# Differential attention: the sign change of the position bias on diagonal tiles, as a product on VectorE in place of identity matmuls on TensorE

## The chip, the cores and the metric

The kernel runs on all 8 cores of one Trainium2 chip, one batch element on each core, with the same program and the same weights. The time is that of the device in microseconds (us), for the slowest core. Before the change it is 1839.29 us (median of 3 runs, 1838.84 to 1840.04).

The engines are named as in the profile: PE is TensorE (matrix products into PSUM), DVE is VectorE, ACT is ScalarE (functions such as the exponential), POOL is GpSimd. Each takes its own instructions in the order in which the program has them, and they wait for each other by semaphores.

## What is computed

One layer of an encoder over 2048 tokens of width 1024: a half feed-forward step, three token mixers side by side (neighbourhood attention, differential attention, attention into 256 memory tokens), gates, an output projection and a second half feed-forward step. The change touches the differential attention alone:

```
alibi = -slopes * |qpos - kpos|                       # one slope per head: 1/4, 1/16, 1/64, 1/256
p1 = softmax(q1 @ k1.T * dk**-0.5 + alibi)            # 4 heads, dk = 64
p2 = softmax(q2 @ k2.T * dk**-0.5 + alibi)
out = (p1 - lam * p2) @ v                             # dv = 128
out = rmsnorm(out, diff_subln) * (1 - lam_init)
```

Keys before a query take the bias -s(q-k), keys behind it -s(k-q). The two differ in sign, and only in a tile of 128 keys by 128 queries on the diagonal do both occur.

## The kernel before

Differential attention is the third of the mixers and works through 16 **blocks**: block 4h+n is head h with the queries 512n to 512n+511. A block has 16 **units**, one for each tile of 128 keys (kt), so there are 256 units U. A unit has three steps.

- **Scores** (`scores(U)`, PE). For each of the two maps, one matmul gives 128 keys by 512 queries in one half of a PSUM pair (`pairs[U % 2]`). The position bias rides along: four further rows of the key and query operands hold it, and the query operand exists twice, `ql` for keys before the queries and `qr` for keys behind them (line 1181). Where the key tile lies inside the block's own queries (kt // 4 == n, 4 of the 16 units, the **diagonal units**), the queries left of column c = 128 (kt % 4) take `qr` (line 1185), the rest `ql` (line 1186), and the 128 columns from c on, where both signs occur, get a correction: a matmul with the identity adds `corr` = -2s max(k-q, 0) to the scores in PSUM (line 1187).
- **Exponential** (ACT, line 1274). One instruction over 128 x 1024 writes `dE[U % 3]` in bfloat16.
- **Values** (`values(U)`, PE, line 1197). Eight matmuls of 129 columns, with `dE` as the stationary operand, add to the sums in three PSUM banks. Column 129 is the softmax's sum.

PE goes by a loop over U: wait for the exponential of U, scores(U + 2), values(U), then a piece of projection work (`jobs(U)`). So scores run two units ahead. The projection work fills the loop: the next block's queries (the q job, line 1132: 4 matmuls in unit 0, 2 each in units 1 and 2), the next head's keys (the k job, line 1136, units 5 to 8) and values (the v job, line 1141, units 10 to 13), and in unit 15 four transposes of the block finished before (the T job, line 1235). Blocks 12 to 15, the last head, have no k and no v job. All these jobs share one PSUM bank, and each waits until DVE has taken the one before out of it.

DVE's order is written out by hand in `dve_df`, block by block: `raw` copies the three banks of the block before (line 1308; the next block's first values wait for it), `free_q` takes out the q job (lines 1294 and 1301), `block_end` normalises the block before (lines 1312 to 1323), `free_k` (lines 1284 and 1285), `normed` (line 1327, which waits for two small ACT functions that ACT runs after the exponential of unit 10), `free_v` (line 1288) and `free_t` (line 1333).

Of the kernel before, what the change touches and what calls it, by code (L numbers as in the profile page):

```python
# [9 lines left out]
ALU = mybir.AluOpType  # L10
# [22 lines left out]
                          "qp", "q", "s", "exp", "pv", "rc", "on", "ot", "oT")]  # L33
    + [f"a_{k}" for k in ("one", "job", "free", "tab", "s", "exp", "f", "pv", "rc", "on", "qf")]
    + [f"d_{k}" for k in ("zero", "one", "con", "aug0", "aug1", "job", "free", "qr", "s", "exp", "acc", "raw", "rc", "w",
                          "ms", "ln", "rs", "wn", "oT")]
    + [f"g_{k}" for k in ("yp", "gp", "sig", "y", "m")]
    + ["lam", "lamx", "wo_p", "wo_x"]
)
# [103 lines left out]
def build_nc():  # L143
# [46 lines left out]
    def bk(i):  # L190
        if 3 <= i <= 6:
            return pairs[(i - 3) // 2][:, 512 * ((i - 3) % 2):512 * ((i - 3) % 2) + 512]
        return last_bank[:, :] if i == 7 else banks[i][:, :]
# [79 lines left out]
    with contextlib.ExitStack() as es:  # L273
# [856 lines left out]
        def pe_df(e):  # L1130
# [34 lines left out]
            def scores(U):  # L1165
                blk, kt = U // 16, U % 16
                h, n, jj = blk // 4, blk % 4, kt % 4
                if kt == 0:
                    e.wait_ge(sm["d_qr"], blk + 1)
                    if n == 0:  # L1170
                        e.wait_ge(sm[f"d_aug{h % 2}"], 32 * (h // 2 + 1))
                        if h:
                            e.wait_ge(sm["d_free"], JOB["k", blk - 1] + 1)
                if U == 0:
                    e.wait_ge(sm["d_con"], 144)
                for m in range(2):
                    ps = pairs[U % 2][:, 512 * m:512 * m + 512]
                    kk = dk[h % 2][m][:, kt * 128:(kt + 1) * 128]
                    ql, qr = dq[blk % 2][m]
                    if kt // 4 != n:  # L1180
                        ins = e.matmul(ps, lhsT=kk, rhs=ql if kt // 4 < n else qr, start=True, stop=True)  # L1181
                    else:
                        c = 128 * jj
                        if jj:
                            e.matmul(ps[:, 0:c], lhsT=kk, rhs=qr[:, 0:c], start=True, stop=True)
                        e.matmul(ps[:, c:512], lhsT=kk, rhs=ql[:, c:512], start=True, stop=False)
                        ins = e.matmul(ps[:, c:c + 128], lhsT=identb[:], rhs=corr[:, h, :], start=False, stop=True)
                ins.then_inc(sm["d_s"], 1)

            def values(U):  # L1190
                blk, kt = U // 16, U % 16
                h = blk // 4
                if kt == 0 and blk % 4 == 0 and h:
                    e.wait_ge(sm["d_free"], JOB["v", blk - 1] + 1)
                for a in range(8):
                    j, m = a // 2, a % 2
                    ins = e.matmul(banks[a // 3][:, (a % 3) * 129:(a % 3) * 129 + 129],  # L1197
                                   lhsT=dE[U % 3][:, m * 512 + j * 128:m * 512 + j * 128 + 128],
                                   rhs=dv[h % 2][:, kt, 0:129], start=(kt == 0 and a % 3 == 0), stop=(kt == NT - 1),
                                   skip_group_check=True)  # L1200
                    if kt == 0 and a % 3 == 0 and blk:
                        ins._wait_ge(sm["d_raw"], 3 * (blk - 1) + a // 3 + 1)
                    if kt == NT - 1 and (a % 3 == 2 or a == 7):
                        ins.then_inc(sm["d_acc"], 1)
# [60 lines left out]
        def act_df(e):  # L1265
            def block_end(blk):
                e.activation(out=dln, in_=dms, func=AF.Ln, scale=1.0 / 128, bias=epsb[:, 0:1]
                             )._wait_ge(sm["d_ms"], blk).then_inc(sm["d_ln"], 1)
                e.activation(out=drs, in_=dln, func=AF.Exp, scale=-0.5)._wait_ge(sm["d_ln"], blk
                                                                                 ).then_inc(sm["d_rs"], 1)  # L1270

            for U in range(256):
                blk, kt = U // 16, U % 16
                e.activation(out=dE[U % 3], in_=pairs[U % 2][:, :], func=AF.Exp,  # L1274
                             bias=-SLOPES[blk // 4] * 512.0 * abs(kt // 4 - blk % 4)
                             )._wait_ge(sm["d_s"], U + 1).then_inc(sm["d_exp"], 1)
                if blk and kt == 10:
                    block_end(blk)
            block_end(16)

        def dve_df(e):
            def free_k(bank, h, n, job):
                c = slice(n * 512, (n + 1) * 512)
                e.tensor_copy(out=dk[h % 2][0][0:64, c], in_=bank[0:64, :])._wait_ge(sm["d_job"], job + 1)
                e.tensor_copy(out=dk[h % 2][1][64:128, c], in_=bank[64:128, :]).then_inc(sm["d_free"], 1)
# [5 lines left out]
            def free_q(bank, blk, job):  # L1291
                for m in range(2):
                    r = slice(64 * m, 64 * m + 64)
                    ins = e.tensor_scalar(out=dq[blk % 2][m][0][r, :], in0=bank[r, :], scalar1=0.125, scalar2=None,
                                          op0=ALU.mult)
                    if m == 0:
                        ins._wait_ge(sm["d_job"], job + 1)
                ins.then_inc(sm["d_free"], 1)
                for m in range(2):
                    r = slice(64 * m, 64 * m + 64)  # L1300
                    ins = e.tensor_copy(out=dq[blk % 2][m][1][r, :], in_=dq[blk % 2][m][0][r, :]
                                        )._wait_ge(sm["d_free"], job + 1)
                ins.then_inc(sm["d_qr"], 1)

            def raw(blk):
                for b in range(3):
                    c = slice(387 * b, min(387 * b + 387, 1032))
                    e.tensor_copy(out=dAf[:, c], in_=banks[b][:, 0:c.stop - c.start]  # L1308
                                  )._wait_ge(sm["d_acc"], 3 * (blk - 1) + b + 1).then_inc(sm["d_raw"], 1)

            def block_end(blk):
                e.reciprocal(out=drc, in_=dA[:, :, :, 128])._wait_ge(sm["d_raw"], 3 * blk).then_inc(sm["d_rc"], 1)
                e.tensor_scalar(out=drc[:, :, 1], in0=drc[:, :, 1], scalar1=nlam, scalar2=None, op0=ALU.mult
                                )._wait_ge(sm["d_rc"], 2 * blk - 1).then_inc(sm["d_rc"], 1)
                for m in range(2):
                    e.tensor_tensor(out=dA[:, :, m, 0:128], in0=dA[:, :, m, 0:128],
                                    in1=drc[:, :, m].unsqueeze(2).to_broadcast([128, 4, 128]), op=ALU.mult
                                    )._wait_ge(sm["d_rc"], 2 * blk).then_inc(sm["d_w"], 1)
                e.tensor_tensor(out=dA[:, :, 0, 0:128], in0=dA[:, :, 0, 0:128], in1=dA[:, :, 1, 0:128], op=ALU.add
                                )._wait_ge(sm["d_w"], 4 * blk - 2).then_inc(sm["d_w"], 1)  # L1320
                e.tensor_tensor(out=dsq, in0=dA[:, :, 0, 0:128], in1=dA[:, :, 0, 0:128], op=ALU.mult
                                )._wait_ge(sm["d_w"], 4 * blk - 1).then_inc(sm["d_w"], 1)
                e.reduce_sum(out=dms, in_=dsq, axis=mybir.AxisListType.X
                             )._wait_ge(sm["d_w"], 4 * blk).then_inc(sm["d_ms"], 1)

            def normed(blk):
                e.tensor_tensor(out=wn.rearrange("p (j c) -> p j c", j=4), in0=dA[:, :, 0, 0:128],
                                in1=drs.unsqueeze(2).to_broadcast([128, 4, 128]), op=ALU.mult
                                )._wait_ge(sm["d_rs"], blk).then_inc(sm["d_wn"], 1)
# [16 lines left out]
                free_v(bk(FIRST[4 + g]), 0, g, 4 + g)  # L1346
            e.wait_ge(sm["d_one"], 3)
            free_q(bk(FIRST[8]), 0, 8)
            for blk in range(16):
                if blk:  # L1350
                    raw(blk)
                if blk < 15:
                    free_q(bk(7), blk + 1, JOB["q", blk])
                if blk:
                    block_end(blk)
                if blk < 12:
                    free_k(bk(7), blk // 4 + 1, blk % 4, JOB["k", blk])
                if blk:
                    normed(blk)
                if blk < 12:  # L1360
                    free_v(bk(7), blk // 4 + 1, blk % 4, JOB["v", blk])
                if blk:
                    free_t(blk)
            raw(16)
# [199 lines left out]
```

## Time and profile before

| | |
|---|---|
| median of the runs | 1839.29 us |
| the profiled execution | 1838.65 us |
| its span, first to last instruction, slowest core | 1837.1 us (the cores lie between 1832.3 and 1837.1) |
| PE busy | 97% of the span |
| DVE busy, ACT busy | 43%, 39% |
| mean granted TensorE clock | 0.996 of full |

The page of the profile cuts the span into 40 slices and gives each engine's busy tenths in each. Differential attention lies between 881 and 1224 us; its block loop starts with the scores of unit 0 at 899.9 us. The matmuls' ends are modelled, so the starts are the better measure: from one start to the next is what a matmul costs in a row of matmuls.

### The profile page before, as it was taken

The page shows a single profiled execution, that of the slowest core. Times are in us where ns is not written, and L with a number is a line of the kernel's source. Part 1 is how long each engine was busy: PE and PEld are TensorE (multiplying, and loading weights), DVE is VectorE, ACT ScalarE, POOL GpSimd, SP SyncE. Part 2 cuts the span into 40 slices and gives each one's busy share as a digit, 9 for nine tenths or more (in the row PEclk, how much of TensorE's full clock was granted, in tenths as well). Part 3 has the DMA queues.
Part 4 walks back from the last instruction along what each step waited for, and adds up shares of the span by engine and source line. Part 5 has one row for each costly group of instructions (what it writes and reads, how often), then busy time and mean ns, then how long its engine had stood idle before and what let it go on. Part 6 is the DMA issues. An engine that isn't in the chain of part 4 may idle for free.

```text
span 1837.1 us, 29117 instructions; the slowest of 8 cores (1832.3 to 1837.1 us)
## 1 busy us (share of the span) xinstructions
PE 1786.2 (97%) x11814; PEld 927.3 (50%) x11814; DVE 794.4 (43%) x1321; ACT 716.4 (39%) x998; POOL 137.4 (7%) x164
## 2 busy tenths in 40 slices
PE   7999999999999999999999999999999999999997
PEld 4444444444554455544577777654454444444443
DVE  3243332422743256655444544545552333314228
ACT  5610111021843266642387887852461101110125
POOL 1010000000011110025000000002100100000000
PEclk9999999999999999999999999999999999999999
DMA  9570413413042333055010101016620704134004
GB/s 176 141 92 1 56 25 46 58 23 35 12 53 24 46 36 53 2 52 49 9 19 2 19 2 19 2 11 85 72 41 7 92 0 52 29 47 58 1 1 184
DMA packets 128720, 79.53 MB, mean 43 GB/s; under 512 B 68880, under 2 KB 116400, under 8 KB 128592
## 3 DMA queue, kind: packets, MB, share of 16 engines
q0 software_dynamic: 123184, 59.03, 26.6%
q1 hardware_dynamic: 5408, 18.64, 3.1%
q8 instruction: 99, 1.62, 0.4%
q14 instruction: 29, 0.24, 0.0%
HBM read 128.28 MB, written 8.39 MB: 74 GB/s over the span
## 4 chain that ended last, share of the span: by engine, by line
PE 91%; ACT 4%; DVE 2%; DMA 1%; issue 1%; POOL 0%; DVEq 0%; SPq 0%; ACTq 0%; POOLq 0%
PE P L494 17%; PE B L440 16%; PE P L770 9%; PE P L456 8%; PE B L456 8%; PE B L1197 5%; PE B L781 4%; PE P L1181 4%; PE B L919 3%; PE P L1401 2%; ACT R L1274 2%; PE B L915 2%; PE B L1132 2%; PE B L655 2%; PE B L952 1%; PE B L1141 1%
## 5 line engine op out<-in xcount | busy, mean ns | idle before, releaser
L507 ACT ACTIVATE R<-B 128x512 f32<-128x512 f32 x176 | 105.0, 597 | 699.0 <-PE B L440 698.9
L440 PE MATMUL B<-hT,R 128*128 128x512 bf16 x1408 | 332.3, 379 | 2.5 <-DMA R<-ffn_w_gate 1.6
L494 PE MATMUL P<-R 128*128 128x512 bf16 x1408 | 313.0, 379 | 1.1 <-DVE xs L547 0.3
L1274 ACT ACTIVATE R<-P 128x1024 bf16<-128x1024 f32 x256 | 253.5, 1023 | 74.6 <-PE P L1181 38.1
L547 DVE SCALAR_TENSOR_TENSOR xs<-P,xs 128x512 f32<-128x512 f32 x256 | 176.8, 691 | 112.9 <-PE P L494 112.2
L440 PEld LDWEIGHTS B<-hT,R 128*128 128x128 bf16 x1408 | 137.1, 98 | 167.7 <-issue 4.4
L494 PEld LDWEIGHTS P<-R 128*128 128x128 bf16 x1408 | 132.1, 97 | 175.5 <-issue 28.9
L770 PE MATMUL P<-hT,R 128*128 128x512 bf16 x768 | 182.5, 382 | 0.0
L531 DVE TENSOR_TENSOR R<-B,R 128x512 bf16<-128x512 f32 x88 | 60.8, 691 | 245.4 <-PE B L456 238.0
L456 PE MATMUL B<-hT,R 128*128 128x512 bf16 x704 | 166.3, 379 | 0.1
L456 PE MATMUL P<-hT,R 128*128 128x512 bf16 x704 | 166.3, 379 | 0.0
L531 DVE TENSOR_TENSOR R<-P,R 128x512 bf16<-128x512 f32 x88 | 60.8, 691 | 236.4 <-PE P L456 224.3
L1197 PEld LDWEIGHTS B<-R 128*128 128x128 bf16 x2048 | 134.4, 98 | 52.1 <-DVE R L1308 1.6
L1197 PE MATMUL B<-R 128*128 128x129 bf16 x2048 | 158.9, 220 | 1.0 <-DVE R L1308 0.6
L799 ACT ACTIVATE R<-P,par 128x512 f32<-128x512 f32 x96 | 65.8, 687 | 184.1 <-DVE R L807 176.4
L807 DVE TENSOR_TENSOR R<-B,R 128x512 f32<-128x512 f32 (+1 forms) x96 | 66.3, 691 | 129.2 <-PE B L781 129.2
L770 PEld LDWEIGHTS P<-hT,R 128*128 128x128 bf16 x768 | 75.6, 99 | 91.7 <-issue 3.2
L1181 PE MATMUL P<-R 128*128 128x512 bf16 x384 | 114.1, 379 | 0.9 <-ACT R L1274 0.9
L456 PEld LDWEIGHTS B<-hT,R 128*128 128x128 bf16 x704 | 68.8, 98 | 83.4 <-issue 0.6
L456 PEld LDWEIGHTS P<-hT,R 128*128 128x128 bf16 x704 | 68.8, 98 | 82.6
L781 PE MATMUL B<-R 128*128 128x512 bf16 x384 | 98.4, 381 | 2.2 <-DVE R L1333 0.8
L993 ACT ACTIVATE R<-P 128x1024 bf16<-128x1024 f32 (+1 forms) x80 | 77.8, 980 | 46.1 <-PE P L934 46.1
(165 smaller groups left out, 1696.7 us busy)
## 6 DMA issues: line engine op xcount, KB each, us to landing
R<-ffn_w_gate POOLq DMA_DIRECT2D x22, 512.0 KB, 8.9
R<-ffn_w_up POOLq DMA_DIRECT2D x22, 512.0 KB, 11.5
R<-ffn_w_down POOLq DMA_DIRECT2D x6, 1536.0 KB, 19.1
y<-R SPq DMA_DIRECT2D x16, 512.0 KB, 2.6
R<-w_in POOLq DMA_DIRECT2D x28, 256.0 KB, 6.7
xs<-x SPq DMA_DIRECT2D x12, 512.0 KB, 7.6
R<-w_gate POOLq DMA_DIRECT2D x24, 256.0 KB, 4.5
R<-nab POOLq DMA_DIRECT2D x4, 768.0 KB, 7.3
```

What stands on the lines that cost most here:

```text
L440: ins = e.matmul(bk(u % 2), lhsT=wgs[s][sl][:, k, cc * 128:(cc + 1) * 128], rhs=hT[:, k, n * 512:(n + 1) * 512], start=(k == 0), stop=(k = ...
L456: ins = e.matmul(bk(2 + u % 2), lhsT=wus[s][sl][:, k, cc * 128:(cc + 1) * 128], rhs=hT[:, k, n * 512:(n + 1) * 512], start=(k == 0), stop= ...
L494: ins = e.matmul(bk(4 + d % 2), lhsT=actT[:, c, t * 128:(t + 1) * 128], rhs=wds[gi % 2][:, c, j * 512:(j + 1) * 512], start=(c == 0), stop ...
L507: e.activation(out=sgs[u % 2], in_=bk(u % 2), func=AF.Silu)._wait_ge(sm[f"f{s}_gate"], u + 1).then_inc(sm[f"f{s}_silu"], 1)
L531: e.tensor_tensor(out=actT[:, cl, n * 512:(n + 1) * 512], in0=bk(2 + u % 2), in1=sgs[u % 2], op=ALU.mult)._wait_ge(sm[f"f{s}_up"], u + 1). ...
L547: e.scalar_tensor_tensor(out=xt, in0=bk(4 + d % 2), scalar=0.5, in1=xt, op0=ALU.mult, op1=ALU.add)._wait_ge(sm[f"f{s}_down"], d + 1).then_ ...
L770: ins = e.matmul(bk(3 + i % 3), lhsT=wgts[b][sl][:, k, :], rhs=hT[:, k, n * 512:(n + 1) * 512], start=(k == 0), stop=(k == KD - 1))
L781: ins = e.matmul(bk(i % 3), lhsT=wbrs[b][sl][:, k, :], rhs=oT[:, k, n * 512:(n + 1) * 512], start=(k == 0), stop=(k == 3))
L993: e.activation(out=naE[U % 4][:, :, 0:w], in_=pairs[U % 2][:, :].rearrange("p (h n) -> p h n", h=2)[:, :, 0:w], func=AF.Exp)._wait_ge(sm[" ...
L1181: ins = e.matmul(ps, lhsT=kk, rhs=ql if kt // 4 < n else qr, start=True, stop=True)
L1197: ins = e.matmul(banks[a // 3][:, (a % 3) * 129:(a % 3) * 129 + 129], lhsT=dE[U % 3][:, m * 512 + j * 128:m * 512 + j * 128 + 128], rhs=dv ...
L1274: e.activation(out=dE[U % 3], in_=pairs[U % 2][:, :], func=AF.Exp, bias=-SLOPES[blk // 4] * 512.0 * abs(kt // 4 - blk % 4))._wait_ge(sm["d ...
```

## The change

`corr` now goes through the exponential once, at the start (ACT, line 1274 of the new program), so it holds exp(-2s max(k-q, 0)). The identity matmuls of the diagonal units are gone. In their place `factor(blk, jj)`, one DVE instruction for each diagonal unit, multiplies the diagonal 128 columns of both maps in `dE` by it, after the exponential and before values(U), and values(U) waits for it (`d_f`). There are 64 of these products, and their place in DVE's order depends on n = blk % 4, since the diagonal units are 4n to 4n+3 of a block. The block end is split into pieces so that products can stand between them.

```
@@ scores
-                        e.matmul(ps[:, c:512], lhsT=kk, rhs=ql[:, c:512], start=True, stop=False)
-                        ins = e.matmul(ps[:, c:c + 128], lhsT=identb[:], rhs=corr[:, h, :], start=False, stop=True)
+                        ins = e.matmul(ps[:, c:512], lhsT=kk, rhs=ql[:, c:512], start=True, stop=True)
@@ values
+                if kt // 4 == blk % 4:
+                    e.wait_ge(sm["d_f"], 4 * blk + kt % 4 + 1)
@@ act_df
+            e.wait_ge(sm["d_con"], 144)
+            e.activation(out=corr, in_=corr, func=AF.Exp).then_inc(sm["d_tab"], 1)
@@ dve_df
+            def factor(blk, jj):
+                part = dE[(16 * blk + 4 * (blk % 4) + jj) % 3].rearrange("p (m n) -> p m n", m=2)[:, :, 128 * jj:128 * jj + 128]
+                e.wait_ge(sm["d_exp"], 16 * blk + 4 * (blk % 4) + jj + 1)
+                e.tensor_tensor(out=part, in0=part, in1=corr[:, blk // 4, :].unsqueeze(1).to_broadcast([128, 2, 128]),
+                                op=ALU.mult).then_inc(sm["d_f"], 1)
...
             for blk in range(16):
+                n = blk % 4
                 if blk:
                     raw(blk)
+                if n == 0:
+                    for jj in range(4):
+                        factor(blk, jj)
                 if blk < 15:
                     free_q(bk(7), blk + 1, JOB["q", blk])
-                if blk:
+                if n == 1:
+                    end_sums(blk)
+                    factor(blk, 0)
+                    end_map(blk, 0)
+                    factor(blk, 1)
+                    end_map(blk, 1)
+                    factor(blk, 2)
+                    end_add(blk)
+                    factor(blk, 3)
+                    end_square(blk)
+                elif blk:
                     block_end(blk)
+                if n == 2:
+                    factor(blk, 0)
+                    factor(blk, 1)
                 if blk < 12:
-                    free_k(bk(7), blk // 4 + 1, blk % 4, JOB["k", blk])
+                    free_k(bk(7), blk // 4 + 1, n, JOB["k", blk])
+                if n == 2:
+                    factor(blk, 2)
+                    factor(blk, 3)
                 if blk:
                     normed(blk)
+                if n == 3:
+                    factor(blk, 0)
+                    factor(blk, 1)
+                    factor(blk, 2)
                 if blk < 12:
-                    free_v(bk(7), blk // 4 + 1, blk % 4, JOB["v", blk])
+                    free_v(bk(7), blk // 4 + 1, n, JOB["v", blk])
+                if n == 3:
+                    factor(blk, 3)
                 if blk:
                     free_t(blk)
```

On DVE every block of the first three heads read alike before. From `free_q` to `free_v` (R and stat are the SBUF region and the small statistics, B the PSUM banks):

```order
L1294 TENSOR_SCALAR R<-B 64x512 x2
L1301 COPY R<-R 64x512 x2
L1312 RECIPROCAL stat<-R 128x8
L1313 TENSOR_SCALAR stat<-stat 128x4
L1316 TENSOR_TENSOR R<-R,stat 128x4x128 x2
L1319 TENSOR_TENSOR R<-R 128x4x128
L1321 TENSOR_TENSOR R<-R 128x512
L1323 TENSOR_REDUCE stat<-R 128x4
L1284 CAST R<-B 64x512
L1285 CAST R<-B 64x512
L1327 TENSOR_TENSOR R<-R,stat 128x512
```

In a block with n = 1 the same stretch now reads as follows; L1318 is the product, and the other lines are the old ones under new numbers (1294 is now 1297, 1301 is 1304, 1312 to 1323 are 1322 to 1338):

```order
L1297 TENSOR_SCALAR R<-B 64x512 x2
L1304 COPY R<-R 64x512 x2
L1322 RECIPROCAL stat<-R 128x8
L1323 TENSOR_SCALAR stat<-stat 128x4
L1318 TENSOR_TENSOR R<-R 128x2x128
L1327 TENSOR_TENSOR R<-R,stat 128x4x128
L1318 TENSOR_TENSOR R<-R 128x2x128
L1327 TENSOR_TENSOR R<-R,stat 128x4x128
L1318 TENSOR_TENSOR R<-R 128x2x128
L1332 TENSOR_TENSOR R<-R 128x4x128
L1318 TENSOR_TENSOR R<-R 128x2x128
L1336 TENSOR_TENSOR R<-R 128x512
```

The first product of the block, which unit 4's values wait for, stands behind `free_q` and the two small sums. In a block with n = 2 the same stretch and what follows it reads (1284 and 1285 are now 1287 and 1288):

```order
L1338 TENSOR_REDUCE stat<-R 128x4
L1318 TENSOR_TENSOR R<-R 128x2x128 x2
L1287 CAST R<-B 64x512
L1288 CAST R<-B 64x512
L1318 TENSOR_TENSOR R<-R 128x2x128 x2
L1349 TENSOR_TENSOR R<-R,stat 128x512
```

Two products stand behind the whole block end, and two behind `free_k`. With n = 0 four products stand between `raw` and `free_q`; with n = 3 three stand ahead of `free_v` and one behind it.

## Rows read from the trace of the kernel before

**Rows 1.** The page: busy us (share of the span) and instructions of each engine.

```profile
PE 1786.2 (97%) x11814; PEld 927.3 (50%) x11814; DVE 794.4 (43%) x1321; ACT 716.4 (39%) x998; POOL 137.4 (7%) x164
```

**Rows 2.** A window: us, busy us (count) of PE, PEld, DVE, ACT, POOL, clock, DMA.

```profile
1040.00:1060.00 20.00, 19.85 (x217) 13.97 (x215) 10.26 (x19) 16.21 (x18) 0.00 (x0) 1.00 0.01 2
```

**Rows 3.** Groups by line and shape, 895 to 1222 us: count, busy us, mean ns, idle before.

```profile
L1187 PE MATMUL P<-R,identb 128*128 128x128 bf16 x128 | 28.2, 220 | 0.0
```

**Rows 4.** Timeline, block 3, scores of a diagonal unit: start, us, engine, line, count, idle before.

```profile
980.49 0.33 PE L1185 MATMUL P<-R 128*128 128x384 bf16 x1
...
981.04 0.62 PE L1197 MATMUL B<-R 128*128 128x129 bf16 x8
981.24 1.02 ACT L1274 ACTIVATE R<-P 128x1024 bf16<-128x1024 f32 x1 [0.42 <-PE P L1187]
```

**Rows 5.** The same timeline, end of block 3 and start of block 4.

```profile
981.94 0.38 PE L1186 MATMUL P<-R 128*128 128x512 bf16 x1
982.14 0.69 DVE L1288 CAST R<-B 128x512 bf16<-128x512 f32 x1 [4.56 <-PE B L1141]
...
984.76 1.35 DVE L1308 COPY R<-B 128x387 f32<-128x387 f32 x3
...
985.78 0.68 PE L1197 MATMUL B<-R 128*128 128x129 bf16 x8
```

**Rows 6.** Timeline of block 7, n = 3; L1197 here is units 4, 8, 10.

```profile
1050.25 1.39 DVE L1294 TENSOR_SCALAR R<-B 64x512 bf16<-64x512 f32 x2 [3.02 <-PE B L1132]
...
1050.93 0.59 PE L1181 MATMUL P<-R 128*128 128x512 bf16 x2
1051.36 0.62 PE L1197 MATMUL B<-R 128*128 128x129 bf16 x8
...
1052.53 0.23 DVE L1313 TENSOR_SCALAR stat<-stat 128x4 f32<-128x4 f32 x1
...
1055.58 0.69 DVE L1323 TENSOR_REDUCE stat<-R 128x4 f32<-128x512 f32 x1
...
1056.23 0.62 PE L1197 MATMUL B<-R 128*128 128x129 bf16 x8
...
1058.01 0.69 DVE L1285 CAST R<-B 64x512 bf16<-64x512 f32 x1
...
1058.54 0.62 PE L1197 MATMUL B<-R 128*128 128x129 bf16 x8
```

**Rows 7.** Timeline of the last head: blocks 13 (three rows) and 14 (two).

```profile
1170.50 1.39 DVE L1294 TENSOR_SCALAR R<-B 64x512 bf16<-64x512 f32 x2 [3.13 <-PE B L1132]
...
1171.05 5.78 ACT L1274 ACTIVATE R<-P 128x1024 bf16<-128x1024 f32 x6 [0.41 <-PE P L1187]
...
1172.30 0.33 PE L1185 MATMUL P<-R 128*128 128x384 bf16 x1
...
1193.43 0.69 DVE L1323 TENSOR_REDUCE stat<-R 128x4 f32<-128x512 f32 x1
...
1194.71 7.65 ACT L1274 ACTIVATE R<-P 128x1024 bf16<-128x1024 f32 x8
```

**Rows 8.** Groups on DVE by shape, neighbourhood attention, 640 to 800 us.

```profile
L1040 DVE TENSOR_TENSOR R<-B,stat 128x256 bf16<-128x256 f32 x32 | 12.1, 419 | 0.0
...
L1027 DVE TENSOR_TENSOR R<-R 128x256 bf16<-128x256 bf16 x24 | 6.8, 284 | 0.0
```

**Rows 9.** Timeline, end of the last block: five exponentials, then the last unit's values.

```profile
1211.22 4.92 ACT L1274 ACTIVATE R<-P 128x1024 bf16<-128x1024 f32 x5
...
1216.28 0.61 PE L1197 MATMUL B<-R 128*128 128x129 bf16 x8 [0.30 <-ACT R L1274]
```

**Rows 10.** Two idle times of PE (in brackets), and a window as in rows 2.

```profile
648.28 1.89 PE L919 MATMUL B<-hT,R 128*128 128x512 bf16 x8 [1.56 <-ACT R L983]
...
899.89 0.38 PE L1186 MATMUL P<-R 128*128 128x512 bf16 x1 [2.42 <-DVE R L1301]
...
900.00:920.00 20.00, 19.34 (x190) 13.15 (x189) 3.33 (x6) 14.87 (x15) 0.00 (x0) 0.91 0.01 2
```

More of the change, by code:

```diff
@@ L35 @@
     + [f"d_{k}" for k in ("zero", "one", "con", "aug0", "aug1", "job", "free", "qr", "s", "exp", "acc", "raw", "rc", "w",
-                          "ms", "ln", "rs", "wn", "oT")]
+                          "ms", "ln", "rs", "wn", "oT", "tab", "f")]
     + [f"g_{k}" for k in ("yp", "gp", "sig", "y", "m")]
@@ L1309, in raw, with end_sums @@
                                   )._wait_ge(sm["d_acc"], 3 * (blk - 1) + b + 1).then_inc(sm["d_raw"], 1)
-            def block_end(blk):
+            def factor(blk, jj):
[3 more added lines that the diff above has]
+                                op=ALU.mult).then_inc(sm["d_f"], 1)
+            def end_sums(blk):
                 e.reciprocal(out=drc, in_=dA[:, :, :, 128])._wait_ge(sm["d_raw"], 3 * blk).then_inc(sm["d_rc"], 1)
@@ L1314, in block_end, with end_map, end_add, end_square @@
                                 )._wait_ge(sm["d_rc"], 2 * blk - 1).then_inc(sm["d_rc"], 1)
[L1315 to L1318, printed above, removed]
+            def end_map(blk, m):
+                e.tensor_tensor(out=dA[:, :, m, 0:128], in0=dA[:, :, m, 0:128],
+                                in1=drc[:, :, m].unsqueeze(2).to_broadcast([128, 4, 128]), op=ALU.mult
+                                )._wait_ge(sm["d_rc"], 2 * blk).then_inc(sm["d_w"], 1)
+            def end_add(blk):
                 e.tensor_tensor(out=dA[:, :, 0, 0:128], in0=dA[:, :, 0, 0:128], in1=dA[:, :, 1, 0:128], op=ALU.add
                                 )._wait_ge(sm["d_w"], 4 * blk - 2).then_inc(sm["d_w"], 1)
+            def end_square(blk):
                 e.tensor_tensor(out=dsq, in0=dA[:, :, 0, 0:128], in1=dA[:, :, 0, 0:128], op=ALU.mult
@@ L1324, in block_end @@
                              )._wait_ge(sm["d_w"], 4 * blk).then_inc(sm["d_ms"], 1)
+            def block_end(blk):
+                end_sums(blk)
[3 more added lines that the diff above has]
+                end_square(blk)
             def normed(blk):
@@ L1348, in dve_df @@
             free_q(bk(FIRST[8]), 0, 8)
+            e.wait_ge(sm["d_tab"], 1)
             for blk in range(16):
+                n = blk % 4
                 if blk:
                     raw(blk)
+                if n == 0:
+                    for jj in range(4):
+                        factor(blk, jj)
                 if blk < 15:
                     free_q(bk(7), blk + 1, JOB["q", blk])
-                if blk:
+                if n == 1:
+                    end_sums(blk)
+                    factor(blk, 0)
+                    end_map(blk, 0)
+                    factor(blk, 1)
+                    end_map(blk, 1)
+                    factor(blk, 2)
+                    end_add(blk)
+                    factor(blk, 3)
+                    end_square(blk)
+                elif blk:
                     block_end(blk)
+                if n == 2:
+                    factor(blk, 0)
+                    factor(blk, 1)
                 if blk < 12:
-                    free_k(bk(7), blk // 4 + 1, blk % 4, JOB["k", blk])
+                    free_k(bk(7), blk // 4 + 1, n, JOB["k", blk])
+                if n == 2:
+                    factor(blk, 2)
+                    factor(blk, 3)
                 if blk:
                     normed(blk)
+                if n == 3:
+                    factor(blk, 0)
+                    factor(blk, 1)
+                    factor(blk, 2)
                 if blk < 12:
-                    free_v(bk(7), blk // 4 + 1, blk % 4, JOB["v", blk])
+                    free_v(bk(7), blk // 4 + 1, n, JOB["v", blk])
+                if n == 3:
+                    factor(blk, 3)
                 if blk:
```

## The prediction

> **What bounds the kernel now.** I read the page first: PE is busy for 97% of the span, DVE for 43% [rows 1]. So the change takes work from the engine that is short and gives it to one that is half idle. Next come the windows over the block loop: in 20 us PE is busy 19.85, ACT 16.2, DVE 10.3, at a granted clock of 1.00 [rows 2]. This holds for blocks 0 to 11, where the projections of the next head fill PE: a microsecond that PE loses there is lost for good. In blocks 12 to 15 there are no such jobs. ACT's exponentials follow each other there at some 0.95 us (six in 5.78 [rows 7]: (5.78 - 1.02) / 5), and PE is only just faster.
>
> The groups by line give the size of what is removed, 128 identity matmuls [rows 3]. Their 220 ns is a latency; the price is read from starts. Last comes the timeline, since everything depends on whether a product is ready when PE wants its values, and DVE takes its instructions in order.
>
> **What goes.** In block 3 the scores of a diagonal unit take from 980.49 to 981.04, 0.55 us [rows 4]; those of a plain unit, with as many columns except the corrections, take from 1050.93 to 1051.36, 0.43 [rows 6]. Two corrections are 0.11 to 0.12; I take 0.11. There are 48 diagonal units in blocks 0 to 11. Blocks 4 and 8 do not gain from unit 2: its scores lie in a time in which PE waits anyway for the shared bank. Two units of block 12 have their scores issued inside block 11, and its unit 3 lies where ACT waits for PE. That makes 46 + 3 = 49 units, 49 x 0.11 = **-5.4 us**. In the last head the rest shortens only PE, which ACT bounds; block 15 may get 0.2 back by ACT running at its own pace, and I spend that at once: the last two units have no scores behind which a product could hide.
>
> **What one product costs.** The nearest row is the same form in neighbourhood attention, 128x256 in bfloat16 from SBUF: 284 ns. A product of the same size with one operand in float32 takes 419 [rows 8]. I take 0.28, as all operands are bfloat16, and keep 0.42 for the range. The Trainium skill, "VectorE: DVE Perf Modes", section "What auto-detection actually checks", says that a two-operand instruction does two elements a cycle if every tensor is 16-bit with step 1; the broadcast over the two maps leaves the innermost step at 1. By it the product takes the fast row's time, and by the slow row each product on the path adds 0.14.
>
> In 20 us DVE has some 10 us to spare, so 64 x 0.28 = 18 us of work over 320 us costs nothing as work. Releases add to it: 0.04 from the end of one DVE instruction to the start of one that waits, and from a release to the first values matmul 0.14 (the last exponential ends at 1211.22 + 4.92 = 1216.14, the values start at 1216.28 [rows 9]). If DVE is free, a product is ready 0.04 + 0.28 + 0.14 = 0.46 after its exponential, and PE has 0.43 of scores to issue in between, behind the same 0.14: hidden. The extra wait on PE, once satisfied, I take as free. What is not free is DVE's order.
>
> **Where the product stands too late.** The block of rows 6 is a good measure for all, since its units 0 to 9 have no corrections, as all units will have none.
>
> Blocks with n = 1 (1, 5, 9): the first product, for unit 4, stands behind `free_q`, which cannot start before the q job of unit 2 is done, and behind two small sums. Those end at 1052.53 + 0.23 = 1052.76. Product 1052.80 to 1053.08, values at 1053.22 in place of 1051.36: 1.86. The second product follows one 0.65 us piece of the block end and costs about 0.1 more; the others are in time, since with its k job a unit takes PE 1.3. Together 1.95, three times: **+5.9**. Queued behind the waiting PE instruction are the scores of unit 7, so ACT runs dry too and gives nothing back.
>
> Blocks with n = 2 (2, 6, 10): unit 8's product stands behind the whole block end, which ends at 1055.58 + 0.69 = 1056.27. Product to 1056.59, values at 1056.73 in place of 1056.23: 0.50. Unit 10's product stands behind `free_k`, which now starts 0.50 later and so ends at 1058.01 + 0.69 + 0.50 = 1059.20; product to 1059.52, values 1059.66, while PE would be there at 1058.54 - 0.11 + 0.50 = 1058.93: 0.73. Together 1.23, three times: **+3.7**.
>
> Blocks with n = 0 (4, 8, 12): unit 0's product stands behind the three copies of `raw`, which end at 984.76 + 1.35 = 986.11. Product to 986.43, values 986.57 in place of 985.78: 0.79. Block 0 has no `raw`. Three times: **+2.4**.
>
> Blocks with n = 3: `free_v` runs from 0.20 to 0.89 after the v job's end [rows 5], the product of unit 15 is ready for PE at 0.89 + 0.04 + 0.28 + 0.14 = 1.35, and PE comes there after scores, values, scores at 0.43 + 0.45 + 0.43 = 1.31. Next to nothing: **+0.1** in all.
>
> The last head: in block 13 `free_q` starts at 1170.50, less one correction 1170.39. From its start to the product's end is 1053.08 - 1050.25 = 2.83, so values start at 1173.36 and the scores of unit 7 at 1173.81, before at 1172.30: **+1.5**. In block 14 the block end ends at 1194.12, the product at 1194.44, values at 1194.58, unit 11's scores at 1195.03 and its exponential at 1195.66 (0.43 of scores, and 0.20 from their end to ACT's start [rows 4]), before 1194.71 [rows 7]: **+0.95**.
>
> The ACT exponential over `corr` falls into the time when ACT waits for the first scores, and costs nothing.
>
> **The sum.** 5.9 + 3.7 + 2.4 + 0.1 + 1.5 + 0.95 = 14.5 lost, 5.4 gained: +9.1. Some DVE instructions in the trace start up to 0.08 before the end of an independent one ahead of them, not 0.04 behind it; at the 14 late products that would be worth up to 1.3 back. I take half: +8.4. The profiled execution took 1838.65 (span 1837.1), which makes 1847.05; the median of the runs is 0.64 above that execution: **1847.7 us**. The change should make the kernel slower by 0.45%; 0.2% either way (3.7 us) is about what a measurement can tell from no change.
>
> **The rivals.**
>
> *The products are ready in time.* Then only the gain is left, 1839.3 - 5.4 = 1833.9, faster. For it: DVE is half idle, and n = 3 shows a place that works. It needs `free_q`, the block end and `free_k` to be done before their diagonal units, and the rows have them late by 1.4, 0.04 and 0.27 us even without the product. It decides in favour of faster once the losses fall under 5.4 of the 14.5, and blocks 1, 5 and 9 alone hold 5.9. Chance 0.04.
>
> *Only the longest wait shows.* If the waits of n = 0 and n = 2 are taken up elsewhere (in the wait for the bank at a block's start, say), n = 1 and block 13 are left: 5.9 + 1.5 - 5.4 = +2.0, 1841.3. Against it: that wait is counted from the end of unit 15, so a late block only moves it. Chance 0.10.
>
> *The slow product.* 0.14 more at 14 places, +2.0: 1849.7. Chance 0.12, by the slower row.
>
> *The clock falls.* After an idle time of 2.42 us PE's granted clock fell for a while: the window behind it has 0.91 granted, 20 x 0.09 = 1.8 us lost. After one of 1.56, eight matmuls of 512 columns took 1.89, as at the upper level [rows 10]. My four waits of n = 1 are 1.5 to 1.9 long, between those rows. Four falls from 2.4 to 1.2 GHz would add 4 x 1.8 = 7.2: 1854.9. Against it: mine are nearer to the shorter row, and stand in dense work. Chance 0.12. This is also what a rule of the Trainium skill points to ("TensorE: Matmul & The Clock Gate", Part 1, on the HAM clock gate): half clock is the default state and activity lifts it, so a change that makes PE wait can lose more than the wait.
>
> *As worked out*, within 1.5 to 3 us of 1847.7: chance 0.62.
>
> **Numbers.** The range goes from 1843.0 to 1855.0: it takes in my case, the slow product and the clock, and leaves out the two lower rivals. Faster 0.04, within 0.2% 0.10, slower 0.86.
>
> **What would show it.** In the new profile PE should have waits for DVE's product line: about 1.9 us in blocks 1, 5 and 9, 0.5 and 0.7 in blocks 2, 6 and 10, 0.8 in 4, 8 and 12, none to speak of in 3, 7 and 11; the scores of a diagonal unit should take 0.43 from start to start; the product's mean should be near 284 ns; the clock in windows of the loop should be 1.00. I am wrong if DVE reaches `free_q` earlier than one unit after the q job, if a satisfied wait costs PE time (64 of them), or if the stall comes with a drop of the clock.

## The result and the profile after

The changed kernel takes 1849.38 us (median of 5 runs, 1847.57 to 1850.9); the kernel before, timed beside it, 1839.47. The ratio is 1.0054 with a 95% interval of 1.0041 to 1.0067: slower by 9.9 us. In some timings below, single executions were slower, with the cores of one die at a lower granted clock, and the ratios and medians are of the others.

The head of the page after, against [rows 1]:

```profile
span 1848.0 us, 28851 instructions; the slowest of 8 cores (1842.4 to 1848.0 us)
PE 1770.5 (96%) x11481; PEld 920.6 (50%) x11686; DVE 808.8 (44%) x1385; ACT 716.3 (39%) x999; POOL 136.5 (7%) x164
```

DVE has 64 instructions and 14 us more than before, PE is less busy, and the span is longer: PE waits. The groups that show it are those of the product (line 1318) and of the values (now line 1198), each asked for by line; "its engine sat idle" counts the time just ahead of them:

```profile
L1318 DVE TENSOR_TENSOR R<-R x64: 278/286/293, 903.2 to 1226.7; 128x256 bf16<-128x256 bf16 x64
...
who waited for it (us, times):
  PE B L1198: 14.0, 16
```

The product has a median of 286 ns, and 16 of the 64 are waited for, 14.0 us in all. This idle time is counted from the modelled end of the matmul before; from start to start the loss is 0.16 us larger (block 5 below: 1.57 recorded, 1.73 lost). Fourteen of the 16 are the late products of the prediction. Here are eight of these in order of time, from the timeline of PE (block 1; block 2, units 8 and 10; block 4; block 5; block 6, units 8 and 10; block 14). Blocks 8 to 10, 12 and 13 have the same again. The two small ones, 0.26 and 0.30, are the last two units of all:

```profile
931.68 0.61 PE L1198 MATMUL B<-R 128*128 128x129 bf16 x8 [1.57 <-DVE R L1318]
...
957.55 0.61 PE L1198 MATMUL B<-R 128*128 128x129 bf16 x8 [0.82 <-DVE R L1318]
...
960.49 0.61 PE L1198 MATMUL B<-R 128*128 128x129 bf16 x8 [0.57 <-DVE R L1318]
...
989.72 0.61 PE L1198 MATMUL B<-R 128*128 128x129 bf16 x8 [0.52 <-DVE R L1318]
...
1015.90 0.61 PE L1198 MATMUL B<-R 128*128 128x129 bf16 x8 [1.57 <-DVE R L1318]
...
1041.86 0.61 PE L1198 MATMUL B<-R 128*128 128x129 bf16 x8 [0.91 <-DVE R L1318]
...
1044.80 0.61 PE L1198 MATMUL B<-R 128*128 128x129 bf16 x8 [0.58 <-DVE R L1318]
...
1204.33 0.61 PE L1198 MATMUL B<-R 128*128 128x129 bf16 x8 [1.42 <-DVE R L1318]
```

Two windows of 20 us, to be read beside [rows 2] and the last of [rows 10]: PE has fallen from 19.85 busy to 18.08 and 18.20, and the granted clock is 1.00 in every window of the loop after the first.

```profile
1000.00:1020.00 20.00, 18.08 (x202) 13.19 (x204) 10.88 (x23) 14.88 (x18) 0.00 (x0) 1.00 0.01 2
1040.00:1060.00 20.00, 18.20 (x196) 12.68 (x196) 9.94 (x23) 14.97 (x17) 0.00 (x0) 1.00 0.24 25
```

One block in detail, block 5 (n = 1), as foretold from block 7 in [rows 6]:

```profile
1013.05 1.39 DVE L1297 TENSOR_SCALAR R<-B 64x512 bf16<-64x512 f32 x2 [3.01 <-PE B L1132]
...
1014.47 0.59 DVE L1304 COPY R<-R 64x512 bf16<-64x512 bf16 x2
1015.09 0.20 DVE L1322 RECIPROCAL stat<-R 128x8 f32<-128x8 f32 x1
1015.33 0.23 DVE L1323 TENSOR_SCALAR stat<-stat 128x4 f32<-128x4 f32 x1
1015.47 0.29 DVE L1318 TENSOR_TENSOR R<-R 128x256 bf16<-128x256 bf16 x1
...
1015.90 0.61 PE L1198 MATMUL B<-R 128*128 128x129 bf16 x8 [1.57 <-DVE R L1318]
...
1016.99 1.02 ACT L1277 ACTIVATE R<-P 128x1024 bf16<-128x1024 f32 x1 [1.57 <-PE P L1186]
```

The scores before end (their last matmul starts at 1014.06 and takes 0.11) at 1014.17, and the values start at 1015.90: 1.73 lost. ACT runs dry behind it for 1.57, as foretold.

Where did the time go? From the start of unit 0's values to the start of unit 255's the loop took 311.8 us before and 321.4 after, +9.7; the other stretches did not change by more than executions differ. Cut at the first values of each block, in us, worked out from the starts in the timelines. The third row is the first experiment below, the kernel without any correction, and so without any wait for one:

| blocks of | n = 0 | n = 1 | n = 2 | n = 3 |
|---|---|---|---|---|
| head 1 before | 20.15 | 20.47 | 20.49 | 20.73 |
| head 1 after | 19.98 | 21.75 | 21.86 | 20.73 |
| head 1, no correction | 20.04 | 20.05 | 20.06 | 20.05 |
| last head before | 17.57 | 17.71 | 17.17 | |
| last head after | 17.39 | 18.99 | 18.03 | |
| last head, no correction | 17.46 | 17.46 | 17.05 | |

A block with n = 3 holds the first wait of the next head's unit 0, since its cut comes after it.

### The profile page after: what moved, and what is told of

It is laid out like the page before. It is cut to its first block, busy times and chain, and to the rows that moved or that the text cites. A ratio compares the mean times of both kernels' runs of the same rounds, so it can differ in the third digit from the quotient of the medians.

```text
span 1848.0 us, 28851 instructions; the slowest of 8 cores (1842.4 to 1848.0 us)
## 1 busy us (share of the span) xinstructions
PE 1770.5 (96%) x11481; PEld 920.6 (50%) x11686; DVE 808.8 (44%) x1385; ACT 716.3 (39%) x999; POOL 136.5 (7%) x164
## 4 chain that ended last, share of the span: by engine, by line
PE 88%; ACT 4%; DVE 4%; issue 2%; DMA 1%; DVEq 0%; POOL 0%; SPq 0%; ACTq 0%; POOLq 0%
PE P L494 17%; PE B L440 16%; PE P L770 9%; PE P L456 8%; PE B L456 8%; PE B L1198 5%; PE B L781 4%; PE P L1181 3%; PE B L919 3%; PE P L1450 2%; ACT R L1277 2%; PE B L915 2%; PE B L655 1%; PE B L1132 1%; PE B L952 1%
## 5 line engine op out<-in xcount | busy, mean ns | idle before, releaser
L494 PE MATMUL P<-R 128*128 128x512 bf16 x1379 | 310.5, 379 | 2.9 <-DVE xs L547 0.5
L1181 PE MATMUL P<-R 128*128 128x512 bf16 x347 | 106.1, 379 | 3.0 <-ACT R L1277 0.9
```

The lines of the kernel that those rows point to most:

```text
L494: ins = e.matmul(bk(4 + d % 2), lhsT=actT[:, c, t * 128:(t + 1) * 128], rhs=wds[gi % 2][:, c, j * 512:(j + 1) * 512], start=(c == 0), stop ...
```

## The experiments

**Without the correction.** The kernel before, with nothing in place of the identity matmuls.

```
-                        e.matmul(ps[:, c:512], lhsT=kk, rhs=ql[:, c:512], start=True, stop=False)
-                        ins = e.matmul(ps[:, c:c + 128], lhsT=identb[:], rhs=corr[:, h, :], start=False, stop=True)
+                        ins = e.matmul(ps[:, c:512], lhsT=kk, rhs=ql[:, c:512], start=True, stop=True)
```

> The kernel before without the 128 identity matmuls and with nothing in their place, so the bias keeps the wrong sign above the diagonal of the diagonal tiles (the computation is changed). It measures the gain term by itself. Theory: 49 units x 0.11 us on the path, 5.4 us, and a few tenths more since blocks 4 and 8 and the last head have no product to wait for: ratio to the kernel before 0.9970 (0.9965 to 0.9976), 1834.0 us. Rival (PE is not the bound there, so taking matmuls away gives nothing): 0.9995 to 1.0005.

This leaves the sign of the bias wrong there. Measured: 0.9972 (0.9961 to 0.9984), and the loop takes 306.4 us, 5.3 less than before. The gain term was 5.4 in the prediction. So PE is the bound in blocks 0 to 11, and 128 small matmuls are worth 0.3% of the kernel. The changed kernel's loop is 15.0 us longer than this one (15.1 without block 0, whose time scatters, see the last section): that is the whole price of the products.

**The products without the wait.** The changed kernel; the products work on a spare tile, at their places, and nobody waits for them.

```
-                if kt // 4 == blk % 4:
-                    e.wait_ge(sm["d_f"], 4 * blk + kt % 4 + 1)
...
-                e.tensor_tensor(out=part, in0=part, in1=corr[:, blk // 4, :].unsqueeze(1).to_broadcast([128, 2, 128]),
+                e.wait_ge(sm["d_f"], 4 * blk + jj)
+                e.tensor_tensor(out=spare[:], in0=corr[:, 0:2, :], in1=corr[:, blk // 4, :].unsqueeze(1).to_broadcast([128, 2, 128]),
```

> The changed kernel with its 64 products in the same places of VectorE's order and of the same size, but written into a spare tile, and with no wait of the values for them (the product is not applied, so the result is changed). Theory (the whole loss is PE's wait for products that stand too late; VectorE's extra 18 us are free): the same as without corrections, 1834.0 us, ratio to the kernel before 0.9970. Rival (the products push the copies behind them, on which PE waits too): 0.998 to 1.003.

Measured: 0.9969 (0.9958 to 0.9981), by the time of the kernel the same as without any product. The loop takes 307.4 us. Its block times show a little more: block 13 takes 17.90 in place of 17.46, blocks 2, 6 and 10 take 0.04 to 0.16 more, and blocks 1 to 15 together 0.7. So DVE's extra work, and what it delays on DVE, costs 0.7 of the 15.1 us, and PE's wait for the products the other 14.4.

**Products early in the blocks with n = 1.** The query copies are cut in two parts and a pair of copies, and the order becomes:

```
+                if n == 1:
+                    end_sums(blk)
+                    end_map(blk, 0)
+                    end_map(blk, 1)
+                    end_add(blk)
+                    factor(blk, 0)
+                    q_part(bk(7), blk + 1, JOB["q", blk], 0)
+                    factor(blk, 1)
+                    q_part(bk(7), blk + 1, JOB["q", blk], 1)
+                    factor(blk, 2)
+                    q_copies(blk + 1, JOB["q", blk])
+                    factor(blk, 3)
+                    end_square(blk)
```

> The changed kernel with a new order on VectorE in the blocks with n = 1 only: the block end's first four steps ahead of the query job's copies, and the four products between these. Theory: the four waits of blocks 1, 5, 9 and 13 (1.73, 1.73, 1.73 and 1.62 us) go, about -6.8 us against the changed kernel: 1842.6 us, ratio to the kernel before 1.0017 (1.0010 to 1.0025). Rival (the wait comes back at the next one of the block, unit 5's product or the key job): 1.003 to 1.005.

Measured: 1.0014 (1.0003 to 1.0024), median 1843.11, foretold 1842.6. Blocks 1, 5 and 9 take 20.1 to 20.2 us in place of 21.7, block 13 takes 17.4 in place of 19.0, and all others but block 0 what they took after the change. The wait does not come back elsewhere.

**Products early in the others.** The counterpart: the old order of the change with n = 1, the order of the next experiment with n = 0, 2 and 3.

> The counterpart of n1_early: the new order of all_early in the blocks with n = 0, 2 and 3, and the changed kernel's order in those with n = 1. Theory (each late product costs for itself): three waits of 0.68 us for unit 0, three times 1.6 us in the blocks with n = 2 and 1.1 us in block 14 go, -8.0 us against the changed kernel, 1841.4 us, ratio to the kernel before 1.0011 (1.0003 to 1.0019). Rival (the waits overlap, so that the two groups do not add up to all_early): 1.002 to 1.0035.

Measured: 1.0010 (1.0000 to 1.0021), median 1841.32, foretold 1841.4. The blocks with n = 2 fall from 21.8 to 20.15, those with n = 3 from 20.73 to 20.06, block 14 from 18.0 to 16.9. The two groups of waits add up: blocks 1 to 15 take 6.3 and 8.0 us less than after the change, together 14.3, and so do those of the next kernel, which has both.

**Products early everywhere.** In blocks with n = 0, unit 0's product goes ahead of `free_t`, before the block, and unit 3's into the block end; in all blocks the block end's first steps go ahead of `free_q`; with n = 2 unit 10's product stands between the two key copies.

```
             for blk in range(16):
...
                 if n == 0:
-                    for jj in range(4):
+                    for jj in range(1 if blk else 0, 3):
                         factor(blk, jj)
...
+                if blk:
+                    end_sums(blk)
+                    end_map(blk, 0)
+                    end_map(blk, 1)
+                if n == 0:
+                    factor(blk, 3)
+                if blk:
+                    end_add(blk)
...
                 if blk < 12:
-                    free_k(bk(7), blk // 4 + 1, n, JOB["k", blk])
+                    k_part(bk(7), blk // 4 + 1, n, JOB["k", blk], 0)
                 if n == 2:
                     factor(blk, 2)
+                if blk < 12:
+                    k_part(bk(7), blk // 4 + 1, n, JOB["k", blk], 1)
...
                 if n == 3:
                     factor(blk, 3)
+                    if blk < 15:
+                        factor(blk + 1, 0)
                 if blk:
                     free_t(blk)
```

> The changed kernel with a new order on VectorE in all blocks: products where their exponential is done and PE has not come yet, the block end ahead of the query job's copies, unit 0's product of the next head ahead of the copy that frees the shared bank. Theory (the loss was order alone): nearly the whole gain is left, minus some 0.2 us in blocks 2, 6, 10 for the key copies: 1834.8 us, ratio to the kernel before 0.9975 (0.997 to 0.9985). Rival (a product on the path between exponential and values costs PE time wherever it stands): 1.000 to 1.003.

> The same kernel as all_early, timed once more with more rounds, since it is to be compared with both kernels. Theory: ratio to the kernel before 0.9968 (0.9960 to 0.9976), that is 1833 to 1835 us; by taking the identity matmuls away alone 0.9972 was measured, so at most that and a little for the order. Rival (the first reading was low by chance and a product on the path costs after all): 0.998 or more.

Measured: 0.9965 (0.9949 to 0.9981) the first time. The second time the median was 1833.55 beside 1839.18 before, but the ratio is 0.9988 with the wide interval 0.9956 to 1.002: by that ratio the rival's 0.998 or more would hold. It comes from one of the nine executions, of 1859.2 us, in which two cores had a granted clock of 0.979 and took 1854.6 and 1857.6 us, the other six 1826.1 to 1834.4; the other eight executions lie between 1832.3 and 1835.2. By the medians the ratio is 0.9969. In this kernel the product has the same duration, and the answer for its line now reads:

```profile
L1333 DVE TENSOR_TENSOR R<-R x64: 272/292/294, 903.3 to 1212.5; 128x256 bf16<-128x256 bf16 x64
...
  PE B L1198: 0.6, 2
```

Two products of 64 are waited for, 0.6 us in all (the last two units of all), and the loop takes 307.1 us, 14.3 less than after the change and as long as without the wait. So a product between exponential and values is free where DVE comes to it in time, and a satisfied wait costs PE nothing. This is the version that beats both kernels, by 4.7 us in the loop against the one before, and by 5.6 and 6.3 by the medians of the two timings. The second timing's interval alone could not show it.

The timeline of DVE in its block 5 shows the places; the product of unit 4 now runs in the time in which DVE waited for the q job:

```profile
1008.15 0.69 DVE L1347 TENSOR_TENSOR R<-R 128x512 f32<-128x512 f32 x1
1009.54 0.29 DVE L1333 TENSOR_TENSOR R<-R 128x256 bf16<-128x256 bf16 x1 [0.70 <-ACT R L1277]
1009.75 0.68 DVE L1304 TENSOR_SCALAR R<-B 64x512 bf16<-64x512 f32 x1
1010.86 0.29 DVE L1333 TENSOR_TENSOR R<-R 128x256 bf16<-128x256 bf16 x1 [0.43 <-ACT R L1277]
1011.18 0.69 DVE L1304 TENSOR_SCALAR R<-B 64x512 bf16<-64x512 f32 x1
```

**The order alone.** The same order of DVE in the kernel before, with its identity matmuls and no products.

```
             def factor(blk, jj):
-                part = dE[(16 * blk + 4 * (blk % 4) + jj) % 3].rearrange("p (m n) -> p m n", m=2)[:, :, 128 * jj:128 * jj + 128]
...
+                pass
```

> The kernel before, identity matmuls included and no products, with the new order on VectorE of all_early. Theory (nothing on VectorE was late before): no change, ratio 0.9995 to 1.0005. Rival (the new order is a gain by itself, and part of what all_early shows is due to it): 0.998 to 0.9990.

Measured: 1.0001 (0.999 to 1.0011). Nothing on DVE was late before, and the gain comes from the matmuls, not from the order.

**POOL's loads at another time.** The n = 2 waits were larger than foretold, in blocks 2, 6 and 10 alone. Their DVE rows differ from block 7's in two places, here block 2 of the changed kernel:

```profile
951.08 2.63 POOL L1080 DMA_DIRECT2D R<-w_in  x3 [79.98 <-PE B L1132]
...
952.00 0.95 DVE L1304 COPY R<-R 64x512 bf16<-64x512 bf16 x2
...
953.22 0.48 DVE L1323 TENSOR_SCALAR stat<-stat 128x4 f32<-128x4 f32 x1
```

The two copies take 0.95 (1.04 in block 6) and the sum 0.48, against 0.59 and 0.23 in other blocks, while POOL issues the next head's weight loads (in block 10, where the copies take 0.91 and the sum 0.49, loads for the gates that follow). The trace of the kernel before had this already, in its block 2:

```profile
948.41 2.63 POOL L1080 DMA_DIRECT2D R<-w_in  x3 [78.84 <-PE B L1132]
...
949.33 0.95 DVE L1301 COPY R<-R 64x512 bf16<-64x512 bf16 x2
...
950.55 0.49 DVE L1313 TENSOR_SCALAR stat<-stat 128x4 f32<-128x4 f32 x1
```

It is the issuing that coincides with the slow rows, and not the traffic. In the changed kernel's block 2 the DMA engines move 0 and 2 GB/s in the two windows of 1 us from 951 to 953, and 143 to 175 from 954 to 958, where DVE's instructions take what they take elsewhere:

```profile
952.00:953.00 1.00, 1.00 (x15) 0.75 (x13) 0.95 (x3) 1.00 (x3) 1.00 (x2) 1.00 0.06 2
...
955.00:956.00 1.00, 1.00 (x14) 0.79 (x12) 0.93 (x3) 0.70 (x2) 0.00 (x0) 1.00 1.74 173
```

The experiment moves the issue:

```
-                e.wait_ge(sm["d_job"], JOB["q", 4 * h - 6] + 1)
+                e.wait_ge(sm["d_job"], JOB["v", 4 * h - 6] + 1)
...
-            e.wait_ge(sm["d_job"], JOB["q", 10] + 1)
+            e.wait_ge(sm["d_job"], JOB["v", 10] + 1)
```

> The changed kernel with POOL's issue of the weight loads moved from the query job of blocks 2, 6 and 10 to the value job of the same blocks. In those blocks VectorE's two copies take 1.04 us in place of 0.59 and a small sum 0.48 in place of 0.23, just while POOL issues. Theory (POOL's issuing slows VectorE by 0.70 us, and this makes the wait of unit 8 there 1.08 in place of the 0.4 to 0.5 foretold): these two groups take 0.59 and 0.23 there, and the idle time of PE before unit 8's values in blocks 2 and 6 falls from 0.82 and 0.91 to about 0.2 (0.16 of a wait is hidden by the modelled end of the matmul before). Rival (something else delays them): as before, 0.8 to 0.9.

Measured, in the timeline of block 2:

```profile
953.25 0.59 DVE L1304 COPY R<-R 64x512 bf16<-64x512 bf16 x2
...
954.11 0.23 DVE L1323 TENSOR_SCALAR stat<-stat 128x4 f32<-128x4 f32 x1
...
958.18 0.61 PE L1198 MATMUL B<-R 128*128 128x129 bf16 x8 [0.21 <-DVE R L1318]
```

The durations are the usual ones again and the idle time before unit 8's values is 0.21 in place of 0.82, so the wait is 0.37. Blocks 2, 6 and 10 take 21.15 us in place of 21.76, 21.86 and 21.74: 0.6 to 0.7 each. In the single timing (1848.72 us) this can't be seen, as block 0 took 1.3 us more in that execution.

**Products late.** With n = 1 all four products go behind the block end, to make the wait long enough for the clock.

```
+                if blk:
+                    block_end(blk)
+                if n == 1:
+                    for jj in range(4):
+                        factor(blk, jj)
```

> The changed kernel with the four products of the blocks with n = 1 behind the whole block end, as in the blocks with n = 2. The wait of unit 4 grows by the block end's 3.5 us to some 5.2 us, four times. Theory by waits alone: +3.5 x 4 = 14 less about 1 that later waits and ACT give back, 1862 us, ratio to the kernel before 1.0125. Rival, or addition (after an idle time above 2.4 us the clock falls, at 1.8 us for each fall): 7 us more, 1869 us, ratio 1.016, with granted clocks below 1 in the windows behind the waits.

Measured: 1.0168 (1.015 to 1.0186), median 1870.55. The wait of unit 4, and windows around it in block 1:

```profile
927.00:930.00 3.00, 2.38 (x27) 1.70 (x25) 1.84 (x4) 2.49 (x3) 0.00 (x0) 1.00 0.00 0
930.00:933.00 3.00, 0.00 (x0) 0.00 (x0) 2.83 (x7) 0.47 (x1) 0.00 (x0) 0.82 0.00 0
933.00:936.00 3.00, 1.55 (x11) 1.26 (x12) 1.68 (x5) 0.00 (x0) 0.00 (x0) 0.50 0.00 0
936.00:939.00 3.00, 3.00 (x19) 1.88 (x18) 0.29 (x1) 1.09 (x2) 0.00 (x0) 0.54 0.02 5
939.00:942.00 3.00, 3.00 (x32) 1.98 (x30) 0.00 (x0) 2.42 (x3) 0.00 (x0) 1.00 0.00 0
```

```profile
934.45 1.02 PE L1198 MATMUL B<-R 128*128 128x129 bf16 x8 [5.07 <-DVE R L1318]
```

Unit 4's values start 3.50 us later than after the change in each of the four blocks, as worked out, and then the clock is at its lower level (0.50 granted, 1.2 GHz): the eight matmuls of unit 4 take 1.02 in place of 0.61. By windows like these it stays there for 4.3, 3.2, 6.0 and 3.3 us behind the start of unit 4's values in blocks 1, 5, 9 and 13. By the end of the block the delay is 5.6, 5.0, 6.4 and 5.1 us. Of these 22.1 us, 14.0 are waits and the rest is 2.1, 1.5, 2.9 and 1.6. At half the clock half of the time is lost, which makes 2.15, 1.6, 3.0 and 1.65, so this rest of 8.1 is the clock. "Waits alone" is out, and the addition held.

## Why the prediction came out as it did

The forecast of 1847.7 us (1843.0 to 1855.0), slower by 8.4 us, stands against 1849.4, slower by 9.9. Step by step, the sums in the loop being compared with its 9.7 us:

- **The gain**, -5.4: measured by itself, 5.3. The sum is right, its places only in part. Blocks 1 to 12 gave 4.95, just what they hold of the forecast. But blocks 13 to 15 gave 0.6, where the prediction left nothing, since it took ACT for the bound there, and block 0, whose time scatters, took 0.25 more in place of 0.44 less.
- **One product**, 0.28 us in the fast row's time: 286 ns. Right, and the slow product is out. What the Trainium skill says ("VectorE: DVE Perf Modes", section "What auto-detection actually checks") of 16-bit operands with step 1 agrees with this row, broadcast included.
- **Waits with n = 1**, 1.95 each and 5.9 in all: 1.71, 1.70 and 1.70 (a block after less the same block without correction), 5.1. The mechanism and the place are as written. The product started 0.09 before the end of the small sum ahead of it, not 0.04 behind it, and unit 5's product was in time.
- **Waits with n = 2**, 1.23 each and 3.7 in all: 1.71, 1.80 and 1.69, 5.2. This is the step that failed in size. I took the times of block 7 for those of blocks 2, 6 and 10, but POOL issues loads in these, and DVE is 0.6 to 0.7 later there, in the trace before the change too. Unit 8's wait was 1.08 in block 6 (the scores before end at 1040.78, the values start at 1041.86) in place of 0.50; unit 10's 0.74, foretold 0.73. With POOL's loads moved, unit 8's wait is 0.37, which is the foretold one less the 0.12 by which the product started earlier than reckoned (0.08 before the end of the reduction, not 0.04 behind it).
- **Waits with n = 0**, 0.79 each and 2.4 in all, and 0.1 for n = 3: 0.68 each, 2.0 in all, since the product again started early (989.29, with the last copy's end at 989.38). Unit 15's product cost nothing.
- **The last head**, +1.5 and +0.95 in blocks 13 and 14, 0 in 15: +1.28 and +0.86 against before (the table), and +0.14 in block 15 (14.37 to 14.51).
- **Half the early starts given back**, -0.65: at 11 of the 14 late products DVE started 0.08 to 0.09 before the end of the instruction ahead; unit 10's three, with n = 2, started 0.03 behind it. Early starts worth 0.12 each would make 1.7 at 14 places, and the 1.3 is what 11 places give, so nearly all of it was right to give back. What spoilt the sum was the n = 2 term. The median came within 1.7 us of the forecast because terms that were too large (n = 1 by 0.8, n = 0 by 0.4) made up for a part of the 1.5 that n = 2 lacked; that is in part luck.
- **The clock**: 1.00 in the loop with waits of 1.73 us. The rival did not come, but it was no idle fear: with an idle time of 5.07 at the same places, 1.5 to 2.9 us each were lost on top. What the Trainium skill says ("TensorE: Matmul & The Clock Gate", Part 1), that idleness brings the half clock back, agrees with that run; behind the changed kernel's waits of 1.73 us the granted clock stayed at 1.00.
- **"Only the longest wait shows"** and **"the products are ready in time"**: both out; the waits add up, and the latter is what the better order makes of the change.

## What to carry to other kernels

Work moved to an engine with half its time free is not free by that: what counts is where the piece stands in that engine's order, and the one who waits for it. Work out for each place when its input is ready, when the engine gets there and when the consumer comes; here the same 64 products cost 15 us in one order and less than 1 us in another. And take the timeline of the very block one speaks of, since a neighbour of the same code can be late by something that only happens there.

## What was not expected of the hardware

- POOL issuing DMAs slows some DVE instructions: two copies of 64x512 from SBUF to SBUF take 0.91 to 1.04 us in place of 0.59 and a 128x4 sum 0.48 in place of 0.23, and this vanishes when the issue is moved. The PSUM copies and two-operand instructions beside them kept their times. The Trainium skill, "SBUF — State Buffer", section "SBUF: two separate sides", says that DVE and GpSimd share one pair of ports that one instruction at a time holds, a DVE instruction in a two-port mode among them. These rows agree with that as far as they go: they show which instructions were longer beside POOL's issues, but not the port or who held it.
- The start of the loop has the same idle time of 2.41 to 2.42 us in all these kernels, but the granted clock around it falls and comes back at different times, so block 0 took from 19.5 to 21.2 us. In two executions of the same kernel (products early everywhere) it took 19.75 and 21.15 us, with a mean granted clock of 0.79 and 0.57 from 899 to 907 us. That is 1.4 us of scatter which has nothing to do with the code, more than the smallest effects here.
- After an idle time of 5.07 us the loss to the clock was 2.1, 1.5, 2.9 and 1.6 us in four places of one execution.
